# Expert entry of a two-layer decoder step: where the query copies, the transposed sample rows and the sample scores stand

### What does this kernel compute?

```
def peer_ffn(x_n, w_q, subkeys, u_tab, v_tab):
    ...
        q = (xt @ w_q).reshape(m, PEER_HEADS, 2, PEER_DK // 2)
        s = jnp.einsum('nhpd,hpkd->nhpk', q, subkeys, preferred_element_type=jnp.float32)
        sv, si = lax.top_k(s, PEER_TOPK)
        cand = (sv[:, :, 0, :, None] + sv[:, :, 1, None, :]).reshape(m, PEER_HEADS, PEER_TOPK * PEER_TOPK)
        ...
        cs, cp = lax.top_k(cand, PEER_TOPK)
        e = jnp.take_along_axis(cidx, cp, axis=-1)
        g = jax.nn.softmax(cs, axis=-1)
        act = jax.nn.gelu(jnp.einsum('nd,nhkd->nhk', xt, u_tab[e], preferred_element_type=jnp.float32))
        return jnp.einsum('nhk,nhkd->nd', (g * act).astype(xt.dtype), v_tab[e])
...
        hp = hp + peer_ffn(rmsnorm(hp, ln_ffn[l]), *pw)
```

### What was edited?

Four things change, in both layers.

1. The factor RTF is copied once to PSUM bank 5 (RTB), and the eight products that norm XP read it from there.
2. Two of these products stand ahead of the queries' first copy; the other six stand two each behind the copies of query tiles 0, 1 and 2. DVE's wait for all eight ahead of the copies goes.
3. On PE the sample rows of X come first (units 0 and 1), as transposes instead of products with an identity, ahead of the wait for the last query copy; the sample scores become unit 2. ACT's copies follow that order.
4. The sample scores' two loops are exchanged: the group of output partitions g is now innermost.

```diff
+        RTB = ps[5][:, 0:TOK]
...
-                pe.wait_ge(h_evac, QROWS * l + 16)
-                pe.wait_ge(sk_in, 16 * (l + 1))
...
                 pe.wait_ge(xrep_ready, l + 1)
-                out = bank(0)
-                for g in range(4):
-                    for q in range(4):
+                for half in range(2):
+                    out = bank(half)
+                    for c in range(4):
+                        mm = pe.transpose(out[:, c * P:(c + 1) * P],
+                                          XREP[:, (4 * half + c) * P:(4 * half + c + 1) * P], ident[:])
+                    mm.then_inc(s_done, 1)
+                pe.wait_ge(h_evac, QROWS * l + 16)
+                pe.wait_ge(sk_in, 16 * (l + 1))
+                out = bank(2)
+                for q in range(4):
+                    for g in range(4):
                         mm = pe.matmul(out[NSAMP * g:NSAMP * (g + 1), q * KEYS:(q + 1) * KEYS],
                                        QT[:, 4 * g + q, SEQ:TOK], SK[:, 4 * g + q, :], start=True, stop=True)
                 mm.then_inc(s_done, 1)
-                for half in range(2):
-                    out = bank(1 + half)
-                    for c in range(4):
-                        mm = pe.matmul(out[:, c * P:(c + 1) * P],
-                                       XREP[:, (4 * half + c) * P:(4 * half + c + 1) * P], ident[:],
-                                       start=True, stop=True)
-                    mm.then_inc(s_done, 1)
...
-                    if unit in (1, 2):
-                        act.activation(XR[:, (unit - 1) * 512:unit * 512], ps[4 + k % 4][:], ACT.Copy).then_inc(s_evac, 1)
+                    if unit < 2:
+                        act.activation(XR[:, unit * 512:(unit + 1) * 512], ps[4 + k % 4][:], ACT.Copy).then_inc(s_evac, 1)
                     else:
-                        dst = 32 if unit == 0 else 4 * (unit - 3)
+                        dst = 32 if unit == 2 else 4 * (unit - 3)
...
-                for c in range(DC):
-                    dve.tensor_tensor(XP[:, c, :], XP[:, c, :], RTF[:], ALU.mult).then_inc(xn_ready, 1)
-                dve.wait_ge(xn_ready, (XN_FFN0, XN_FFN1)[l] + DC)
+                link(dve.tensor_copy(RTB, RTF[:]))
+
+                def normed(c):
+                    dve.tensor_tensor(XP[:, c, :], XP[:, c, :], RTB, ALU.mult).then_inc(xn_ready, 1)
+
+                for c in range(NORMED_FIRST):
+                    normed(c)
                 for t in range(COUNT[f"wq{l}"]):
                     dve.wait_ge(mm_done, SPLIT[f"wq{l}"] + 2 * (t + 1))
                     dve.tensor_tensor(QT[:, t, :], ps[t % SLOTS][:, 0:TOK], RTF[:], ALU.mult).then_inc(h_evac, 1)
+                    for c in range(NORMED_FIRST + 2 * t, min(NORMED_FIRST + 2 * t + 2, DC)):
+                        normed(c)
...
+NORMED_FIRST = 2
```

### What does the profiler show before the change?

The page is one execution under the profiler, slowest core; times in us unless marked ns, Lnnn a source line. Parts: engine busy times, 40 slices in busy tenths (PEclk is TensorE's granted clock), DMA queues, the critical chain, the costliest instruction groups (busy, mean ns, idle before and its releaser), DMA issues.

```text
span 2068.2 us, 40571 instructions
## 1 busy us (share of the span) xinstructions
PE 2007.0 (97%) x12978; PEld 1789.0 (86%) x12978; DVE 1431.6 (69%) x3285; ACT 968.8 (47%) x1955; POOL 895.5 (43%) x736
## 2 busy tenths in 40 slices
PE   7999999999999999999998999999999999999997
PEld 5789999999998888887665589999999998888886
DVE  4443997677768887886315244996777768877886
ACT  2635557444445555554114235556444445555554
POOL 0036998766672111220000056998766662112220
PEclk9999999999999999999999999999999999999999
DMA  4343555444449987885825043555444458988882
GB/s 156 102 165 129 183 183 182 154 142 140 138 144 319 314 306 258 298 292 203 327 85 203 33 160 131 186 184 179 147 142 140 138 179 309 315 288 275 294 294 104
DMA packets 117413, 409.50 MB, mean 198 GB/s; under 512 B 14658, under 2 KB 15842, under 8 KB 116322
## 3 DMA queue, kind: packets, MB, share of 16 engines
q1 hardware_dynamic: 94752, 333.75, 45.6%
q0 software_dynamic: 18432, 67.12, 10.9%
q10 hardware_dynamic: 4162, 7.82, 1.0%
HBM read 406.84 MB, written 1.66 MB: 198 GB/s over the span
## 4 chain that ended last, share of the span: by engine, by line
PE 60%; issue 24%; POOL 14%; DMA 1%; POOLq 0%; DVE 0%; ACTq 0%; ACT 0%; DVEq 0%
PE ps L530 32%; POOL lo L1593 14%; PE ps L438 7%; PE ps L439 7%; PE ps L437 7%; PE ps L506 6%; DMA wg<-in_wg 1%; POOLq L1592 0%; PE ps L382 0%; DVE X L1120 0%; POOLq L1597 0%; PE ps L553 0%; ACTq L922 0%; DVE RT L1116 0%; ACTq L924 0%
## 5 line engine op out<-in xcount | busy, mean ns | idle before, releaser
L1593 POOL TENSOR_TENSOR lo<-raw,hi 128x512 fp32r<-128x512 f32 x576 | 743.6, 1294 | 490.6 <-ACT hi L818 446.8
L818 ACT ACTIVATE hi<-raw 128x512 fp32r<-128x512 f32 x1088 | 654.3, 624 | 490.7 <-PE ps L439 490.6
L437 PE MATMUL ps<-XH,hi 128*128 128x256 f32 x2048 | 584.6, 285 | 0.7 <-POOL lo L1593 0.7
L438 PE MATMUL ps<-XL,hi 128*128 128x256 f32 x2048 | 581.0, 284 | 0.0
L439 PE MATMUL ps<-XH,lo 128*128 128x256 f32 x2048 | 577.5, 282 | 0.0
L530 PE MATMUL ps<-hi,WH 128*128 128x512 f32 x1024 | 398.3, 389 | 0.0
L530 PE MATMUL ps<-hi,WL 128*128 128x512 f32 x1024 | 398.3, 389 | 0.0
L530 PE MATMUL ps<-lo,WH 128*128 128x512 f32 x1024 | 398.3, 389 | 0.0
L437 PEld LDWEIGHTS ps<-XH,hi 128*128 128x128 f32 x2048 | 390.5, 191 | 1.1 <-POOL lo L1593 1.1
L438 PEld LDWEIGHTS ps<-XL,hi 128*128 128x128 f32 x2048 | 388.8, 190 | 0.0
L439 PEld LDWEIGHTS ps<-XH,lo 128*128 128x128 f32 x2048 | 384.5, 188 | 0.0
(11 more groups left out here) (268 smaller groups left out, 2267.3 us busy)
## 6 DMA issues: line engine op xcount, KB each, us to landing
raw<-in_stream SPq DMA_DIRECT2D x592, 512.0 KB, 3.3
pg<-in_pool SPq DMA_DIRECT2D x64, 320.0 KB, 5.4
SK<-in_sk ACTq DMA_DIRECT2D x2, 1024.0 KB, 8.3
X<-in_x SPq DMA_DIRECT2D x1, 1152.0 KB, 5.8
out_y<-X SPq DMA_DIRECT2D x1, 1152.0 KB, 4.2
wg<-in_wg ACTq DMA_DIRECT2D x1, 1024.0 KB, 10.5
rows<-in_u_rows,SE POOLq DMA_INDIRECT x64, 5.1
rows<-in_v_rows,SE POOLq DMA_INDIRECT x64, 5.3
```

What stands on the lines that cost most here:

```text
L437: pe.matmul(ps[s][:, 0:n], h, xh[:, c, 0:n], start=c == 0, stop=False)
L438: pe.matmul(ps[s][:, 0:n], h, xl[:, c, 0:n], start=False, stop=False)
L818: act.activation(hi[k % 4][:], raw[s][:, half * HALF:(half + 1) * HALF], ACT.Copy)\
L1593: pool.tensor_tensor(lo[k % 4][:], raw[k // 2][:, half], hi[k % 4][:].bitcast(F32), ALU.subtract)\
```

### How fast was the old version?

| what | value |
|---|---|
| time, median of 3 runs | 2069.66 us (2068.74 to 2070.76) |
| span of the profiled execution | 2068.2 us |
| PE busy | 2007.0 us (97%) |
| DVE busy | 1431.6 us (69%) |
| ACT busy | 968.8 us (47%) |
| POOL busy | 895.5 us (43%) |
| layer 0's expert entry | about 133 to 198 us |
| layer 1's expert entry | about 1209 to 1277 us |

### What was expected?

PE was taken to bound the kernel; 3.94 us from the removed waits, 1.4 from layer 1's clock and 4.94 from transposes and sample scores sum to 10.3, so 2069.66 becomes 2059.4 us, range 2055.5 to 2064 for 8 in 10.

### Faster or slower?

Run time went down by 0.63%.

The changed kernel took 2055.54 us at the median of 4 runs (2052.56 to 2060.12), the kernel before 2069.59 us beside it (4 runs, 2068.74 to 2070.76). The ratio is 0.9937, with a 95% interval from 0.9924 to 0.995: faster by 0.6%. The forecast was 2059.4 us with a range from 2055.5 to 2064; the median lies 0.04 us inside its lower edge. In a second set of runs it gave a ratio of 0.9935 (0.9918 to 0.9951).

The account below looks back on a forecast made before the run.

Parts of the forecast that it names:

- Bound: Whole kernel: PE, busy 2007.0 of 2068.2 us, sets the end, so whatever shortens its way through a stage moves all that follows.
- Part 1: Expert entry, DVE's order and factor in a bank: PE's wait at query tile 4 goes, 1.97 us per layer, 3.94 both.
- the order alone: DVE's query copies: without the bank's speed, tile 0 would be copied at 142.8 us, still 3.1 us early.
- Rival D: DVE's products XP: reading the factor from a bank brings nothing; time stays 2059.4 us; chance included in the forecast's 0.68.
- Parts 2 and 3: PE behind the queries: eight transposes first, sample scores at 0.042 us pitch; 2.65 instead of 5.12 us, 4.94 gained both layers.
- my lower bound: Sample scores on PE: shortest pitch taken as possible, 0.029 us, from alternating products of only 32 columns.
- What could take it back: Behind the entry, ACT's bank copies and DVE's top-k chain to the gates: no wait of PE's expected, the shift goes through.
- at the gates: DVE's chain up to PE's turn of the gates: 1.08 us of slack; a rival, chance 0.08, had gain lost there.
- Rival C: PE behind the new stage: clock drops after transposes and narrow products, 2068 to 2077 us; chance 0.07.
- The attention: Layer 1's attention: its clock drops can each come out a microsecond or two longer or shorter, widening only the range.
- the strip below 2056: Whole kernel's time: an outcome under the 2056 to 2062 us forecast band, chance 0.03.

### Why was the prediction right?

**Bound.** That PE sets the end, and that a gain at the entry goes through, held: both bodies kept their length to 0.11 us. That 0.11 is at the first prompt score: its second record now starts 0.21 us behind the first, since the sample scores stand ahead of it; with the turned rows ahead of it, it was 0.11.

**Part 1.** Removing the wait gave 2.07 us in layer 0 where 1.97 was forecast; I had left out the slow first pitch behind a wait, 0.10 us. The products from the bank take 446 ns (0.45 forecast), the copy 0.46 (0.45). That the order alone would do was forecast rightly, but with a slip: 142.8 us for the first emptied bank holds 1.5 us for the copy of the factor into a bank, which that version does not need; it was 140.76. Rival D fell: the bank shortens the products from 1.54 to 0.45 us. Beside the new order this brings nothing on the path, as forecast. In layer 1 1.5 us of clock went too, 1.4 forecast. That this term came out was in part luck: the kernel with TensorE's edits alone had the stall in both layers and no half clock behind either.

**Parts 2 and 3.** The steps were right and one of their terms was mis-sized. The transposes' pitch is (1.04 - 0.27) / 7 = 0.110 us, 0.117 was taken, 0.05 us per layer. The sample scores' pitch is (1.08 - 0.276) / 31 = 0.026; I took 0.042 and my lower bound was 0.029. That is the term that was off: 31 x 0.016 = 0.5 us per layer, 1.0 in all. The bound was wrong because it came from products of 32 columns that alternate between two halves; I read their 0.029 as the least distance PE can issue at. It is none: in the trace the records of the four groups start 0.006 to 0.008 us apart, and the next four follow some 0.11 us behind the four before. So four run side by side in the time of one, and the mean over the 31 distances comes out a little under 0.112 / 4 = 0.028. The Trainium skill ("TensorEngine Tiling (Array Packing)", Overview) has up to 4x for a dimension of at most 32; the trace agrees: four records in 0.11 us, where on the full array one takes 0.112.

**What could take it back.** Nothing at the gates. DVE and PE both came 4.6 us earlier in layer 0, and between DVE's last gate copy and PE's turn of the gates lie the same 1.08 us (341.78 to 342.86), for the earlier trace rows:

```profile
340.63 1.15 DVE L1242 COPY SG<-CM 128x32 f32<-128x32 f32 x1
...
342.86 0.38 PE L495 MATMUL ps<-ident,E 128*128 128x128 f32 x2
```

**Rival C, the clock.** It did not fall at the transposes and narrow products or behind them. PE over the 100 us from the first transpose on, layer 0 and layer 1 of the kernel after (busy (count), granted clock, DMA share, GB/s):

```profile
184.63:284.63 100.00, 100.00 (x870) 1.00 0.50 168
1254.30:1354.30 100.00, 100.00 (x870) 1.00 0.51 168
```

The Trainium skill's rule that transposes do not count as busy in the way that products do ("TensorE: Matmul & The Clock Gate", Part 4: PE-mode transpose) is not judged by this: the transposes take some 1 us here, and no run tests it.

**The attention.** I had said that it can come out a microsecond or two longer or shorter, and put it at nothing in the centre. It gave 2.12 us between the two profiles, and over the ten profiles with the same code it varies by 6.9. The lower end of the range held about 3 us for it: 2059.4 less 0.8 for the pitch of 0.029 is 2058.6, and the end was 2055.5. So of the 13.2 us between the two profiles 10.2 (2 x 5.08) come from the stages that the change shortens, 1.5 from the clock behind the old stall, 2.1 from the attention and -0.6 from the start and the bodies.

**How much of the hit was luck.** The number came out less safely than the mechanism. The measured 2055.54 us lies in the strip below 2056 to which I gave a chance of 0.03. That chance and a range for 8 in 10 that begins at 2055.5 do not go together, and the range held by 0.04 us. Two things pushed the same way: the stages gave more than forecast (11.65 us with the clock, 10.3 forecast), and the rest came from outside them. The medians moved by 14.05 and, in the second set of runs, by 12.67 us (2068.98 to 2056.31), more than the 11.7 us of both stages and the clock. Whether the attention is shorter on average with the new entry is open: the changed kernel's two profiles have 236.37 and 237.09 us, but the kernel before has only one, with 238.49. By the interval of the ratio the whole gain is 10.3 to 15.7 us.

### What carries over to other kernels?

Work that shares an engine with the emptying of a bank belongs behind the first copy, and a source that another engine's work holds up can be moved to a bank; either was enough here. Small products that fill separate groups of output partitions should change the group with each product: 16 of them took 1.08 instead of 2.46 us for one exchange of loops, and an f32 transpose costs half a product with an identity. When an edit should bring a few microseconds and the runs spread by more, split the trace into stretches and compare those; and where PE idles for several microseconds at a time, products with an unused result in the gap brought 8 to 9 us, nearly as much as the two shortened stages in both layers (10.2).

### What did the runs show of the hardware?

- The clock behind a short wait is not the same each time. 1.80 us of idle at the same place was followed by half clock in one of four cases in two profiles (layer 1 of the kernel before, 1.5 us lost). Longer idle, 5.6 and 5.7 us ahead of the kv products, was followed by it in the kernel before and in the kernel after.
- A product of DVE with both operands in SBUF takes up to 1.56 us while POOL works on SBUF beside it, and 0.45 us with one operand in a bank.
- Where PE goes from products that fill 128 output partitions to products that fill 32, or back, the starts are 0.20 us apart instead of 0.11, and on the way back the second record costs 0.10 us more.
- Phase u's products run at one of two paces for their first 120 us. In PE's stretches, the kernel after and the one with the sample scores first, 21 to 100 us behind the first prompt score:

```profile
207.61:286.61 79.00, 79.00 (x667) 1.00 0.55 183
```

```profile
207.77:286.77 79.00, 79.00 (x673) 1.00 0.53 186
```

  79.00 us hold 667 products or 673, at the same full clock and without idle time, 0.9% apart. It makes bodies of 779.9 or 778.6 us, and one execution can have one of each. What sets it stays open; the short one was seen only with the sample scores first or with groups outermost, and not every time.
